# LayerNorm's inverse deviation as one power operation on GpSimd in place of a bit guess and three Newton steps on VectorE

### What is the reference?

```python
def layer_norm(x, g, b):
    xf = x.astype(jnp.float32)
    mu = jnp.mean(xf, axis=-1, keepdims=True)
    var = jnp.mean(jnp.square(xf - mu), axis=-1, keepdims=True)
    y = (xf - mu) * lax.rsqrt(var + LN_EPS) * g.astype(jnp.float32) + b.astype(jnp.float32)
    return y.astype(x.dtype)

def reference(...):
    h = x
    for i in range(DEPTH):                        # DEPTH = 2
        mix = dsa_attention(...) if i < N_A_LAYERS else moba_attention(...)
        h = layer_norm(ALPHA * h + mix, ln_g[i, 0], ln_b[i, 0])
        ffn = hier_moe(h, ...)                    # 32 experts, w_gate, w_up, w_down of each read in full
        h = layer_norm(ALPHA * h + ffn, ln_g[i, 1], ln_b[i, 1])
        ple = (p[i] @ w_ple[i]) * jax.nn.sigmoid(h @ w_ple_gate[i])
        h = layer_norm(ALPHA * h + ple, ln_g[i, 2], ln_b[i, 2])
    return h
```

### What does the change do?

GpSimd computes `var + EPS`, raises it to the power of a constant -0.5 with one `tensor_tensor`, and where ScalarE needs it, `-mean * dev`. Two handovers are new: `spread_ready` from VectorE to GpSimd and `deviated` (and `scale_ready`) back. The bit guess and Newton steps go from VectorE. The calls stand in GpSimd's stream at different places for each LayerNorm: of LayerNorms 0 and 3 both behind the issue of the rows' DMAs and ahead of the broadcasts; of 1 and 4 block 0 ahead of the DMA issue, block 1 behind it and ahead of the broadcasts; of 2 and 5 both behind the broadcasts.

```diff
+        half_power = sb("half_power", [P, 1])
+        powers_ready, spread_ready, widened, deviated = sem("powers_ready"), sem("spread_ready"), sem("widened"), sem("deviated")
         @block.gpsimd
         def _(pool):
+            def deviation(n, b):
+
+                mean, raw, dev, var, minus_mean = (mv[:, b, i:i + 1] for i in (0, 1, 2, 3, 5))
+                pool.wait_ge(spread_ready, TB * n + b + 1)
+                nc.gpsimd.tensor_scalar(var, raw, EPS, None, ALU.add).then_inc(widened, 1)
+                pool.wait_ge(widened, TB * n + b + 1)
+                nc.gpsimd.tensor_tensor(dev, var, half_power[:, :], ALU.pow).then_inc(deviated, 1)
+                if n < 3 * DEPTH - 1:
+                    pool.wait_ge(deviated, TB * n + b + 1)
+                    nc.gpsimd.tensor_scalar(minus_mean, mean, dev, -1.0, ALU.mult, ALU.mult).then_inc(scale_ready, 1)
+
...
+            nc.gpsimd.memset(half_power[:, :], -0.5).then_inc(powers_ready, 1)
+            pool.wait_ge(powers_ready, 1)
             for n in range(3 * DEPTH):
                 if n:
                     pool.wait_ge(rows_ready, 4 * n)
                 if n % 3 == 0:
                     pool.wait_ge(mixed, 4 * (n // 3) + 1)
-                elif n % 3 == 1:
+                if n % 3 == 1:
+                    deviation(n, 0)
                     pool.wait_ge(main[n // 3].comb, 4 * NGRP)
                 for k, par in enumerate((ln_g, ln_b)):
                     pool.dma_start(lnp[0:1, k, :], par[n // 3, n % 3:n % 3 + 1, :]).then_inc(row_in[k], 16)
+                if n % 3 == 0:
+                    deviation(n, 0)
+                if n % 3 < 2:
+                    deviation(n, 1)
                 for k in range(2):
                     pool.wait_ge(row_in[k], 16 * (n + 1))
                     nc.gpsimd.partition_broadcast(lnp[:, k, :], lnp[0:1, k, :]).then_inc(lnp_ready, 1)
+                if n % 3 == 2:
+                    deviation(n, 0)
+                    deviation(n, 1)
             nc.gpsimd.iota(spare[:, :], [[1, 1]], base=0, channel_multiplier=0, allow_small_or_imprecise_dtypes=True)
...
             def normalize(n, b):
 
-                mean, raw, dev, var, minus_half, minus_mean = (mv[:, b, i:i + 1] for i in range(6))
+                mean, dev = mv[:, b, 0:1], mv[:, b, 2:3]
                 assert (n, b) not in ((0, 1), (3, 1))
-                link(V.bn_aggr(mv[:, b, 0:2], stats4 if (n, b) == (3 * DEPTH - 1, 1) else stats[:, b, :, :]))
-                V.tensor_scalar(var, raw, EPS, None, ALU.add).then_inc(vs, 1)
-                steps[0] += 1
-                link(V.tensor_scalar(minus_half, raw, EPS, -0.5, ALU.add, ALU.mult))
-                link(V.tensor_scalar(dev.bitcast(I32), var.bitcast(I32), -0.5, float(0x5F3759DF), ALU.mult, ALU.add))
-                for _ in range(3):
-                    link(V.scalar_tensor_tensor(var, dev, minus_half, dev, ALU.mult, ALU.mult))
-                    link(V.scalar_tensor_tensor(dev, var, 1.5, dev, ALU.add, ALU.mult))
-                if n < 3 * DEPTH - 1:
-                    V.tensor_scalar(minus_mean, mean, dev, -1.0, ALU.mult, ALU.mult).then_inc(scale_ready, 1)
+                V.bn_aggr(mv[:, b, 0:2], stats4 if (n, b) == (3 * DEPTH - 1, 1) else stats[:, b, :, :]).then_inc(spread_ready, 1)
+                if n == 3 * DEPTH - 1 or not by_expert_rows(n):
+                    dve.wait_ge(deviated, TB * n + b + 1)
                 if n < 3 * DEPTH - 1 and not by_expert_rows(n):
                     V.tensor_scalar(xhat_half(n, b, 0), acc_half(n, b, 0), mean, dev, ALU.subtract, ALU.mult).then_inc(normed_low, 1)
...
             def router(layer):
 
                 c0, c1 = Choice(layer, 0), Choice(layer, 1)
...
+                V.bn_aggr(mv[:, 1, 0:2], stats[:, 1, :, :]).then_inc(spread_ready, 1)
+                dve.wait_ge(deviated, TB * 3 * layer + 1)
                 s0 = c0.logits()
...
                 s0 = c0.in_group()
-                after(ln)
-                V.tensor_scalar(minus_mean, mean, dev, -1.0, ALU.mult, ALU.mult).then_inc(scale_ready, 1)
+                dve.wait_ge(deviated, TB * 3 * layer + 2)
                 s1 = c1.logits()
```

More of the change, by code:

```diff
@@ L820, in router @@
                 c0, c1 = Choice(layer, 0), Choice(layer, 1)
[L821 to L829, removed]
-                after(ln)
[L831 to L836, removed]
+                V.bn_aggr(mv[:, 1, 0:2], stats[:, 1, :, :]).then_inc(spread_ready, 1)
+                dve.wait_ge(deviated, TB * 3 * layer + 1)
                 s0 = c0.logits()
-                after(ln)
-                ln = newton_step()
                 after(s0)
                 s0 = c0.group_peak()
-                after(ln)
-                ln = newton_square()
                 after(s0)
                 s0 = c0.group_at_peak()
-                after(ln)
-                ln = newton_step()
                 after(s0)
                 s0 = c0.group_first()
-                after(ln)
-                ln = newton_square()
                 after(s0)
                 s0 = c0.group_penalty()
-                after(ln)
-                ln = newton_step()
                 after(s0)
                 s0 = c0.in_group()
-                after(ln)
-                V.tensor_scalar(minus_mean, mean, dev, -1.0, ALU.mult, ALU.mult).then_inc(scale_ready, 1)
+                dve.wait_ge(deviated, TB * 3 * layer + 2)
                 s1 = c1.logits()
```

### Where does the old version spend its time?

How to read it: one execution, slowest core, us unless ns; L and a number is a source line. 1 busy time by engine, 2 the same in 40 slices (tenths; PEclk the granted TensorE clock), 3 DMA queues, 4 the chain that set the end, 5 groups by cost and what they waited for, 6 DMA issues and landing times.

```text
span 1157.6 us, 11865 instructions
## 1 busy us (share of the span) xinstructions
PE 909.7 (79%) x5070; PEld 402.1 (35%) x5070; DVE 271.8 (23%) x706; ACT 181.5 (16%) x418; POOL 22.8 (2%) x34
## 2 busy tenths in 40 slices
PE   8999976676767676688999998686766676766996
PEld 6865331222122222132488553131312122211333
DVE  4744311001010101010734361010101010101056
ACT  2233210101010101010324241010101001100121
POOL 0001000000000000000200100000000000000011
PEclk9999998889798989789999999888888878887998
DMA  9984899999999999999994189999999999999951
GB/s 353 406 352 162 357 428 427 429 428 427 427 427 428 427 427 428 427 421 401 386 416 188 61 311 427 429 427 427 429 427 427 430 427 427 429 427 424 415 225 37
DMA packets 52076, 439.32 MB, mean 380 GB/s; under 512 B 3890, under 2 KB 5554, under 8 KB 29490
## 3 DMA queue, kind: packets, MB, share of 16 engines
q1 hardware_dynamic: 50514, 436.86, 90.8%
q10 hardware_dynamic: 1120, 1.57, 0.4%
q0 software_dynamic: 384, 0.05, 0.0%
HBM read 437.42 MB, written 1.05 MB: 379 GB/s over the span
## 4 chain that ended last, share of the span: by engine, by line
DMA 51%; PE 44%; DVE 3%; SPq 1%; issue 1%; ACT 0%; DVEq 0%
DMA ring<-in_w_down 18%; DMA ring<-in_w_gate 16%; DMA ring<-in_w_up 15%; PE bank L1282 13%; PE bank L1062 7%; PE bank L1070 6%; PE bank L1320 6%; PE bank L1181 5%; PE bank L1268 3%; PE bank L1155 1%; SPq L364 1%; PE bank L1172 1%; DMA ring<-in_w_in_a 1%; DVE acc L936 1%; PE bank L1218 1%
## 5 line engine op out<-in xcount | busy, mean ns | idle before, releaser
L1282 PE MATMUL bank<-ring,scratch 128*32 128x512 f32 x2048 | 305.3, 666 | 106.9 <-DMA ring<-in_w_up 67.1
L1320 PE MATMUL bank<-ring,scratch 128*32 128x512 f32 x1024 | 172.7, 715 | 80.5 <-DMA ring<-in_w_down 69.7
L1282 PEld LDWEIGHTS bank<-ring,scratch 128*32 128x32 f32 x2048 | 70.5, 119 | 299.2 <-issue 153.5
L1320 PEld LDWEIGHTS bank<-ring,scratch 128*32 128x32 f32 x1024 | 37.9, 127 | 203.2 <-DMA ring<-in_w_down 101.7
L936 DVE TENSOR_TENSOR acc<-acc,bank 128x512 f32<-128x512 f32 x60 | 39.5, 677 | 283.5 <-PE bank L1352 283.5
L1268 PE MATMUL bank<-scratch,h 128*128 128x128 f32 x512 | 71.6, 289 | 26.4 <-DVE acc L936 19.1
L1268 PEld LDWEIGHTS bank<-scratch,h 128*128 128x128 f32 x512 | 62.9, 197 | 61.1 <-issue 57.6
L1062 PE MATMUL bank<-hT,ring 128*128 128x256 f32 (+2 forms) x464 | 83.2, 336 | 0.9 <-DMA ring<-in_w_in_a 0.9
L553 ACT ACTIVATE scratch<-bank,cols_ln 128x128 f32<-128x128 f32 x128 | 51.7, 454 | 200.7 <-PE bank L1268 199.3
L1062 PEld LDWEIGHTS bank<-hT,ring 128*128 128x128 f32 (+1 forms) x464 | 72.6, 189 | 9.6 <-ACT hT L463 1.5
L1070 PE MATMUL bank<-ring,hT 128*128 128x512 f32 (+1 forms) x208 | 70.5, 495 | 0.4 <-ACT hT L472 0.4
(11 more groups left out here) (155 smaller groups left out, 538.8 us busy)
## 6 DMA issues: line engine op xcount, KB each, us to landing
ring<-in_w_gate SPq DMA_DIRECT2D x64, 2048.0 KB, 31.8
ring<-in_w_up SPq DMA_DIRECT2D x64, 2048.0 KB, 35.3
ring<-in_w_down SPq DMA_DIRECT2D x64, 2048.0 KB, 35.9
ring<-in_w_ple_gate SPq DMA_DIRECT2D x4, 2048.0 KB, 24.0
ring<-in_w_in_a SPq DMA_DIRECT2D x3, 2048.0 KB, 17.3
ring<-in_w_o_a SPq DMA_DIRECT2D x2, 2048.0 KB, 21.2
ring<-in_w_q_b SPq DMA_DIRECT2D x2, 2048.0 KB, 20.0
ring<-in_w_o_b SPq DMA_DIRECT2D x2, 2048.0 KB, 20.9
```

Of the source, the lines that this page charges most:

```text
L1282: ins = mm(o[lane, :], xgT[:, k, lane], expert_row(S, first_slot, kind, quarters, e, k), start=(k == 0), stop=(k == GATE_ROWS - 1))
L1320: return mm(bank[4 + half_][lane, :], midT[:, k, lane], expert_row(S, c, DOWN, in_quarters(DOWN, place), e, k)[:, half_ * 512:(half_ + 1) ...
```

### How fast was the old version?

| | us |
|---|---|
| median of 3 runs | 1158.76 (1158.33 to 1160.61) |
| profiled execution | 1159.76 |
| its span in the trace | 1157.6 |
| PE busy | 909.7 (79%) |
| DVE busy | 271.8 (23%) |
| ACT busy | 181.5 (16%) |
| POOL (GpSimd) busy | 22.8 (2%), 34 instructions |
| DMA | 439.32 MB, mean 380 GB/s |

### What happened to the run time?

Change in run time: +1.9%.

The changed kernel takes 1181.07 us (1180.88 to 1181.49) against 1159.01 us before in the same comparison: 1.0189 times as long, 95% interval 1.0171 to 1.0207. The span of its profiled execution is 1179.0 us, 21.4 us over the 1157.6 us of before.

A forecast was written before the change was run, and what follows sets the result against it. It took a serial chain around the LayerNorms, not a busy engine, to bound the kernel. 1158.8 us plus 14 at the boundary and 4 at the end, give or take 1, gave 1177 us, range 1166 to 1194.

The forecast's parts named there:

- 14 at the layer boundary: LayerNorm 1 to 2: broadcasts and rows slip, LayerNorm 2's deviation and TensorE's transposes wait; 11 to 15 us, 14 in the sum.
- 4 at the end: End of the kernel: the same sequence delays the first row block from 1139.55 to about 1147; some 4 us late.
- near 587: Forecast time of LayerNorm 2's deviation on GpSimd, in place of 575.5, as GpSimd must change its program after the broadcasts.
- a weight stream that might stretch the changes: At the boundary: the running expert-weight stream may lengthen GpSimd's program changes; no separate size, within the 11 to 15 us.
- the change back: GpSimd's switch of program from broadcasts to plain operations, ahead of a deviation; read from a 6.67 us idle time.
- One premise: Around the layer boundary: the ring is full and the weight stream stands still, so a microsecond there moves everything behind it.
- The layer starts: At the layer starts: GpSimd's program change hides behind TensorE's gate products; no term in the sum.
- The gain: Deviations on the path: 1.1 us on GpSimd instead of 2.03 on VectorE; 0.9 us gained each, at most 4 us.
- The dearer case: LayerNorms 1 and 4: the change back falls behind the wait instead of ahead; two more of 7 us, about 1191 us.

The follow-up runs named there:

- run 1177: Not a run label: <kept> says "Before the run 1177 us were forecast"; 1177 us is the forecast time of the changed kernel, which measured 1181.07 us.

### Why the forecast held, and by what it was off

Before the run 1177 us were forecast, from 1166 to 1194, with 0.92 for slower; measured were 1181.07 us against 1159.01 us.

**How the forecast adds up.** It had 18 us of loss, 14 at the layer boundary and 4 at the end. The profiled executions differ by 21.4 us: 14.05 at the boundary, 5.86 at the end, and 1.5 in the two stages that were put at nothing. The medians differ by 22.06 us.

**The boundary was forecast at 11 to 15 us, 14 in the sum, and took 14.05 us.** The boundary is the stretch from LayerNorm 1's first aggregation to LayerNorm 3's. The steps were those forecast: broadcasts of LayerNorm 1 late (564.52 in place of 556.52), rows late, broadcasts of LayerNorm 2 behind them, 7.50 us of change, deviation at 587.46 where "near 587" was written. One part was not in the forecast, as a term of its own: of the 14.05 us, 2.6 are TensorE at the lower clock. It had stood for 12.06 us, the granted clock was 0.50 (1.2 GHz) behind that, and 8 transposes took 2.01 in place of 1.04 us. The forecast's own steps, the deviation at 587 in place of 575.5, give 11.5 us, and the later start of TensorE was worth 11.5. The rest of its 14 stood for a weight stream that might stretch the changes; the change took 7.50 us here and 7.08 us at LayerNorm 5, where 6.7 had been read. So the sum came out right with the lower clock in the place of a stretched change, and that part is luck.

**Two causes share the boundary.** With the deviations of LayerNorms 2 and 5 back on VectorE, the change back no longer stands ahead of them, and the boundary still took 117.88 us in place of 112.63. There the broadcasts of LayerNorm 1 come late behind their own change, VectorE's rows slip, LayerNorm 2's Newton steps meet its broadcasts (1.15 us for a step of 0.22), TensorE stood for 4.08 us and was slower behind it. By this comparison, which is an estimate since two kernels differ in more than one wait, the change back ahead of the deviation makes some 9 of the 14 us, and the late broadcasts some 5.

**One premise was misread, without harm.** The forecast let the weight stream stand still around the boundary with a full ring. It ran at 386 to 405 GB/s there, before and after, and stood almost still only later: at 188 and 61 GB/s in the two slices of the kernel before from 608 to 666 us (not 580 to 640). What was concluded from it, that a microsecond lost at the boundary moves everything behind it, did hold: from LayerNorm 3 to 4 it took 452.63 us against 451.89, so none of the 14.05 us was won back.

**The end was forecast at 4 us and took 5.86 us.** The term was mis-sized. The first row block was to slip from 1139.55 to about 1147, 7.5 us; it began at 1164.41, which is 9.3 us late once the 15.54 us by which this stage started later are taken off. The 1.8 us between the two are what the end took over its forecast. LayerNorm 5's broadcasts, which before ended at 1134.51, ended 6.3 us late, and the change took 7.08 us; 6 and 6.7 us lead to 1147.2. The larger part, 0.97 us, is the deviation itself with its handover (1163.44 to 1164.41), for which that time has no room.

**The layer starts were forecast to hide their change, and did within what can be seen.** Changes of 9.70 and 9.91 us ahead of the broadcasts left 0.75 us in the first stage and 0.74 us from LayerNorm 3 to 4, and kernels without any such change differ in the latter stage by over 1 us among each other (450.56 to 451.89). In the first stage the four kernels with a change back ahead of LayerNorm 1 reached its first aggregation at 551.64 to 552.22 us, the four without at 551.12 to 551.41. So some tenths of a microsecond may belong to it there; one execution of each was looked at, and it stays open.

**The gain was forecast at 0.9 us a deviation and at most 4 us in all; it is 0.8 us at best, and 1.3 us in all where it could be measured alone.** From the end of the aggregation to the start of `h` on VectorE it took 1.95 us before (551.42 to 553.37) and 1.16 us after (552.17 to 553.33). To the start of `h` on ScalarE it is 2.07 and 1.79 us, since GpSimd needs 0.52 us more for `-mean * dev`. The estimate of 1.1 us fits the first way and not the second. In kernels without broadcasts, the power operation was worth 1.3 us of medians (1157.62 against 1158.87 us): 1.7 us at the end, and a loss of 0.6 us at the boundary, where the deviation queues on GpSimd behind the arrival of the rows. So in a kernel without broadcasts the change is a gain of 0.1%.

**The dearer case was left at a small weight, and did not come.** It had the change ahead of LayerNorm 1's and 4's first deviation behind the wait for the statistics, two times 7 us more. In the compiled stream it stands ahead of that wait, and the trace shows the deviation 0.18 us behind the aggregation's end (552.17 to 552.35). In a kernel with the deviations of LayerNorms 2 and 5 back on VectorE the same kind of change fell ahead of LayerNorm 3's first deviation, behind the issue of the rows' DMAs. Then it did cost: 9.5 us from LayerNorm 3 to 4 (461.40 against 451.89), and the kernel took 1174.90 us where 1159 to 1162 had been expected. One iota for which nobody waits, placed behind LayerNorm 2's broadcasts, called the same change 88 us earlier and brought the kernel to 1166.13 us. Of the 22 us, 6.1 are left then, 5.1 of them at the boundary, from the broadcasts of LayerNorm 1 and what they delay.

### What carries over to other kernels?

An operation moved to GpSimd is priced with its neighbours in GpSimd's stream, not by its own time: look for idle time with nothing to wait for where the kind of operation changes, and count how often, and on which waits, the new order has it. If both kinds are needed, keep each kind together, or call the change early with an operation that nobody waits for, in a stretch where GpSimd is idle anyway. An engine that serves two consumers in program order also lends each the other's delays: a deviation behind a broadcast waits for the rows, whatever its own inputs do.

### What did the runs show of the hardware that was not expected?

- A memset on GpSimd ran between broadcasts with no change of program (0.17 us, directly behind them), while an iota at the same place waited 7.27 us. Both write one element.
- The change of program took 6.06 us ahead of the broadcasts of LayerNorm 4 and 9.70 and 9.91 us ahead of those at the layer starts, in one execution. Over all kernels of this case it took 5.59 to 11.15 us. What makes the difference was not isolated.
- While GpSimd broadcasts, VectorE's small operations with two SBUF tensors as inputs took up to 1.20 us in place of 0.22 (1.18 in the kernel before; in the same kernel without broadcasts none took over 0.22); `tensor_scalar` and `bn_stats` beside a broadcast kept their 0.15 and 0.69 us. The Trainium skill, "GPSIMD Engine Reference", section "8. Key points", names contention with VectorE instructions that have two SBUF inputs; the trace agrees.
- TensorE's granted clock was 1.00 ahead of one idle time of 12.06 us and 0.50 behind it. Behind one of 4.08 us, with the deviations of LayerNorms 2 and 5 back on VectorE, the 8 transposes took 1.61 us in place of 1.04.
